# Band attention with GpSimd-weighed probabilities and the values as the loaded operand, on one Trainium2 core

## Chip, core and metric

The kernel runs on one core of one Trainium2 chip. The metric is the device time of one execution in microseconds (us), the median of several runs. TensorE (PE, with its weight loads as PEld), VectorE (DVE), ScalarE (ACT), GpSimd (POOL) and SyncE (SP) each work through an instruction stream of their own, in order, and wait for each other on semaphores.

## What is computed

The reference is a first transformer block, a second network of two layers behind it, 512 tokens and 1024 features throughout. The change touches only the band attention of the first block:

```python
def windowed_gqa(q, k, v, sink):       # 8 heads of 64 features, 2 heads of keys and values
    qb = q.reshape(b, nb, ATTN_BLOCK, N_KV_HEADS, GQA_GROUP, hd)
    kw, vw = band_keys(k), band_keys(v)            # the block of 128 before, its own, the one behind
    scores = jnp.einsum('bnqhgd,bnkhd->bhgqk'...) * (HEAD_DIM ** -0.5)
    scores = jnp.where(valid, scores, MASK_VALUE)  # |qpos - kpos| <= 128
    m = jnp.maximum(jnp.max(scores, axis=-1, keepdims=True), sink_b)
    e = jnp.exp(scores - m)
    p = e / (jnp.sum(e, axis=-1, keepdims=True) + jnp.exp(sink_b - m))
    o = jnp.einsum('bnhgqk,bnkhd->bnqhgd', p, vw)
...
merged = (sigmoid(g_attn) * (attn @ w_attn_proj) + sigmoid(g_conv) * (conv @ w_conv_proj))
x = x + merged @ w_out
```

Behind it stand the router, the experts and the second network, which the change leaves alone.

## The kernel before

Each engine's program is written out by hand, and its order is the order of execution. The attention is 32 **items**, one for each head and block `t` of 128 queries; an item has two key blocks (256 columns, `t` 0 and 3) or three (384 columns, `t` 1 and 2), 80 blocks in all. Every engine runs a loop over **steps**; in step `i`:

- PE does the scores of item `i` (`psS`, two banks), the transposes of item `i - 2` (`psT`), and the products of probabilities and values of item `i - 3` (`psO`), with the turned probabilities as the loaded operand and 65 columns of values moved, of which the last is ones and gives the sum of the probabilities. Every fp32 product of this kind stands in the trace as two passes.
- DVE adds the mask and takes the row's maximum (a custom instruction); after each four items it adds the sink, takes a reciprocal and writes the weighed outputs to `tok`.
- ACT takes `exp` of item `i` and of the sink, and copies the turned probabilities of item `i - 2` out of `psT`.

**Beside the loop.** At step 2 PE does a gate product of 24 matmuls (`gate_tile(3)`). From step 14 (`CONV_STEP`) it begins each step with four matmuls of the convolution's projection (`mergec`, psA, line 1904), 21 steps of them, 84 in all; the last 12 stand behind the loop. They need `conv_hi` (DVE, steps 3 to 6) and `conv_lo` (POOL). At the steps `WEIGHT_STEPS = (3, 4, 13, 15, 18, 21, 27, 33)` ACT rounds a weight piece to its high part, in the order of `MERGE_ORDER`: cp0, cp1, ap2, ap3, wo0 (first half), cp2, cp3, ap0; behind the loop come wo0 (second half) and ap1. POOL makes each low part (`split_weight`, line 1288) as soon as the high part is there, and has nothing else to do in the loop. DVE also has one addition and four reciprocals of a gate at steps 9 to 12, and a product of 128x512 for each finished `mergec`.

**Behind the loop** the outputs, tokens by features in `tok`, are turned by 16 transposes (line 1919), split in `attn_hi` (ACT) and `attn_lo` (DVE), and `mergea` multiplies them by the pieces ap0 to ap3, the first two outputs `m` = 0, 1 side by side (lines 1930 to 1932). `m` = 2 and 3 need the piece ap1. Then come `wo` and the rest.

**The pair attention** of the second network (lines 1714 to 1765, 1412, 3905 to 3927) is in the same kernel, at 815 to 895 us: there POOL weighs the probabilities before they are turned (line 1412) and the values are the loaded operand, 64 columns of them (line 1724).

## Time and profile before

| | |
|---|---|
| median of 3 runs | 1920.62 us (1920.11 to 1922.07) |
| the profiled execution | 1922.27 us, its span 1920.5 us |
| PE busy over the span | 1842.4 us, 96% |
| DVE, ACT, POOL busy | 1022.2, 826.5, 587.8 us |
| granted PE clock, mean | 0.989 |
| the band attention's loop | about 206.8 to 270.5 us |

An engine's busy time counts the instructions at work, so a PE that is busy is not necessarily at its peak: matmuls overlap, and the time from the start of one to the start of the next is what one costs. The chain that ended last says which work set the end.

### The profile page before, as it was taken

The page shows a single profiled execution, that of the slowest core. Times are in us where ns is not written, and L with a number is a line of the kernel's source. Part 1 is how long each engine was busy: PE and PEld are TensorE (multiplying, and loading weights), DVE is VectorE, ACT ScalarE, POOL GpSimd, SP SyncE. Part 2 cuts the span into 40 slices and gives each one's busy share as a digit, 9 for nine tenths or more (in the row PEclk, how much of TensorE's full clock was granted, in tenths as well). Part 3 has the DMA queues.
Part 4 walks back from the last instruction along what each step waited for, and adds up shares of the span by engine and source line. Part 5 has one row for each costly group of instructions (what it writes and reads, how often), then busy time and mean ns, then how long its engine had stood idle before and what let it go on. Part 6 is the DMA issues. An engine that isn't in the chain of part 4 may idle for free.

```text
span 1920.5 us, 27356 instructions
## 1 busy us (share of the span) xinstructions
PE 1842.4 (96%) x10538; PEld 1446.3 (75%) x10538; DVE 1022.2 (53%) x2005; ACT 826.5 (43%) x1566; POOL 587.8 (31%) x419
## 2 busy tenths in 40 slices
PE   8999999997878999999999999999999999999998
PEld 7878889842323777767888888889878888888886
DVE  3170442521111859663476676742577725767677
ACT  4123651311111533375544545353377645444543
POOL 3344431011110223356322223233055643232221
PEclk9999999999999999999999999999999999999999
DMA  7223404699999412120132223222203012233321
GB/s 241 93 92 116 144 1 154 249 392 419 420 420 377 157 45 88 36 97 25 64 128 92 88 88 116 97 99 67 45 2 89 2 44 88 88 128 109 115 88 44
DMA packets 86866, 252.04 MB, mean 131 GB/s; under 512 B 12212, under 2 KB 19700, under 8 KB 74448
## 3 DMA queue, kind: packets, MB, share of 16 engines
q1 hardware_dynamic: 81344, 238.79, 33.8%
q0 software_dynamic: 4592, 9.30, 1.3%
q8 instruction: 85, 1.39, 0.3%
q10 hardware_dynamic: 800, 2.20, 0.3%
q14 instruction: 45, 0.37, 0.1%
HBM read 241.89 MB, written 15.73 MB: 134 GB/s over the span
## 4 chain that ended last, share of the span: by engine, by line
PE 88%; DVE 4%; issue 3%; ACT 3%; DMA 2%; POOL 0%; ACTq 0%; DVEq 0%; POOLq 0%
PE psA L1599 42%; PE psS L2047 6%; PE psA L1642 3%; PE psA L2011 3%; PE psO L1829 2%; PE psT L1829 2%; PE psS L1829 2%; PE psO L2349 2%; PE psT L2399 2%; PE psA L1464 2%; DVE x L3076 1%; DMA big<-in_w_down_e 1%; PE psA L1778 1%; PE psS L2386 1%; PE psS L1642 1%
## 5 line engine op out<-in xcount | busy, mean ns | idle before, releaser
L1288 POOL TENSOR_TENSOR w_slot<-ring,w_slot 128x1024 fp32r<-128x1024 f32 (+1 forms) x81 | 214.1, 2658 | 523.2 <-ACT w_slot L2428 523.0
L1599 PE MATMUL psA<-hT_hi,w_slot 128*128 128x512 f32 x960 | 297.9, 389 | 0.0
L2428 ACT ACTIVATE w_slot<-ring 128x1024 fp32r<-128x1024 f32 (+2 forms) x183 | 196.8, 1086 | 163.2 <-DVE ring L3076 75.0
L1599 PEld LDWEIGHTS psA<-hT_hi,w_slot 128*128 128x128 f32 x960 | 180.2, 188 | 37.4
L1599 PE MATMUL psA<-hT_lo,w_slot 128*128 128x512 f32 x480 | 186.7, 389 | 0.0
L3076 DVE TENSOR_TENSOR w_slot<-ring,w_slot 128x1024 fp32r<-128x1024 f32 x98 | 119.9, 1224 | 116.0 <-ACT w_slot L2428 116.0
L3076 DVE TENSOR_TENSOR x<-psA,x 128x512 f32<-128x512 f32 (+1 forms) x186 | 117.1, 661 | 104.3 <-PE psA L1599 68.8
L1599 PE MATMUL psA<-w_slot,hid_part 128*128 128x512 f32 x672 | 161.4, 389 | 0.0
L2428 ACT ACTIVATE big<-psA 128x512 f32<-128x512 f32 (+5 forms) x135 | 62.3, 483 | 211.4 <-PE psA L1599 121.4
L1599 PEld LDWEIGHTS psA<-w_slot,hid_part 128*128 128x128 f32 x672 | 126.1, 188 | 26.2
L2428 ACT ACTIVATE scr<-scr,stat 128x384 f32<-128x384 f32 (+3 forms) x224 | 123.8, 554 | 18.7 <-DVE stat L4061 9.4
L1288 POOL TENSOR_TENSOR ring_lo<-ring,early_hi 128x1024 fp32r<-128x1024 f32 x34 | 82.5, 2430 | 123.7 <-ACT early_hi L2428 123.7
L1436 POOL TENSOR_SCALAR scr<-scr,stat,big 128x128 f32<-128x128 f32 (+3 forms) x128 | 77.5, 616 | 99.6 <-DVE stat L4028 99.4
L1599 PEld LDWEIGHTS psA<-hT_lo,w_slot 128*128 128x128 f32 x480 | 90.1, 188 | 18.6
L2428 ACT ACTIVATE hid_part<-scr 128x512 fp32r<-128x512 f32 x98 | 59.7, 625 | 97.7 <-DVE scr L3076 97.6
L3076 DVE TENSOR_TENSOR hid_part<-scr,hid_part 128x512 fp32r<-128x512 f32 x98 | 96.8, 1012 | 3.0 <-ACT hid_part L2428 1.8
L3076 DVE TENSOR_TENSOR big<-psA,small 128x512 f32<-128x512 f32 x32 | 20.6, 685 | 135.0 <-PE psA L1464 135.0
L2047 PE MATMUL psS<-ring,big 128*64 128x512 f32 x192 | 75.8, 686 | 15.5 <-issue 15.5
L2428 ACT ACTIVATE big<-psS 128x256 f32<-128x256 f32 (+3 forms) x26 | 8.4, 338 | 187.8 <-PE psS L2047 162.8
L1599 PE MATMUL psA<-hT_lo_early,early_hi 128*128 128x512 f32 x224 | 88.0, 393 | 0.0
L2428 ACT ACTIVATE big<-psT 128x384 f32<-128x384 f32 (+3 forms) x120 | 50.9, 424 | 51.6 <-PE psT L2399 33.1
L1599 PE MATMUL psA<-w_slot,hT_hi 128*128 128x256 f32 x384 | 70.1, 285 | 1.3 <-DVE big L1145 1.1
(542 smaller groups left out, 4425.7 us busy)
## 6 DMA issues: line engine op xcount, KB each, us to landing
ring<-in_mlp_w SPq DMA_DIRECT2D x32, 2048.0 KB, 8.1
ring<-in_w_in SPq DMA_DIRECT2D x8, 2048.0 KB, 8.0
ring<-in_w_gate_e SPq DMA_DIRECT2D x14, 1024.0 KB, 16.5
ring<-in_w_up_e SPq DMA_DIRECT2D x14, 1024.0 KB, 20.5
ring<-in_w_down_e SPq DMA_DIRECT2D x13, 1024.0 KB, 28.1
big<-in_w_down_e SPq DMA_DIRECT2D x12, 1024.0 KB, 26.6
ring<-in_ab_w_in SPq DMA_DIRECT2D x5, 2048.0 KB, 8.5
scr<-in_w_down_e SPq DMA_DIRECT2D x7, 1024.0 KB, 26.1
```

Of the source, the lines that this page charges most:

```text
L1288: nc.gpsimd.tensor_tensor(part(w_lo, c), raw_piece(c), part(w_hi, c).bitcast(F32), ALU.subtract)\
L1436: nc.gpsimd.tensor_scalar(at, at, fac[:, n_items + i:n_items + i + 1], gate3[:, it["t"], it["head"], 1 + it["branch"]:2 + it["branch"]], A ...
L1464: ins = pe.transpose(o[:, c * P:c * P + k], a, ident[0:k, 0:k])
L1599: ins = pe.matmul(o, a, b, start=(at == 1), stop=(at == 3 * len(terms)))
L1642: return pe.matmul(o[:, :], a[:, t * P:(t + 1) * P], b[:, k, :], start=(not h and at == 0), stop=(h == 1 and at == 3 * HALF - 1))
L1829: ins = pe.matmul(KEPT_BANK[q][t][:, :], a[:, k, at], b[:, k, :], start=(not e and k == 0 and a is hi and b is wh), stop=(e == LAST - 1 an ...
L2011: ins = pe.matmul(o[at:at + ROWS, :], ehidT[:, p, k * P + at:k * P + at + ROWS], dn[(2 * b + half) % UNITS][:, k, part * 512:(part + 1) * ...
L2047: ins = pe.matmul(psS[p][at:at + ROWS, :].rearrange("p (h n) -> p h n", h=2), xT[:, p, k, at:at + ROWS], gu[(2 * b + half) % UNITS][:, k], ...
L2349: ins = pe.matmul(o[HD * g:HD * (g + 1), at:at + P], v2[:, b, branch, g, 0:HD], pt[g][:, b * P:(b + 1) * P], start=(it["first"] and not br ...
L2399: ins = pe.transpose(psT[k % 2][:, b * P:(b + 1) * P], probs[k % PROBS][:, b * P:(b + 1) * P], ident)
L2428: return nc.scalar.activation(o, i, f, **kw)
L3076: return nc.vector.tensor_tensor(o, a, b, op)
```

## The change

The 32 items are reordered: pairs of heads side by side (`hp`), and for each pair the four blocks `t`, so that the sizes go 2, 2, 3, 3, 3, 3, 2, 2 key blocks in each group of eight. The outputs of a pair come as features by tokens, head `2 hp` in partitions 0 to 63 and head `2 hp + 1` in 64 to 127 of one bank, with the values as the loaded operand (128x64) and 128 columns of turned probabilities moved. No turn of the outputs is left behind the loop. The probabilities are weighed before they are turned: ACT's `exp` accumulates the sums, DVE adds the sink and takes the reciprocals of two items, POOL multiplies. The lags grow: transposes at step `i - 5`, values at `i - 8` (every second step), and the loop has 40 steps. All 96 matmuls of `mergec` are in it. POOL, too, now does its low parts step by step.

```diff
+BAND_TURN, BAND_VALUES, BAND_PROBS, BAND_TURNED = 5, 8, 7, 4
@@ POOL
-            for m in range(4):
-                pool.wait_ge(conv_in_hi, m + 1)
-                nc.gpsimd.tensor_tensor(conv_lo[:, m, :], conv[:, m, :], conv_hi[:, m, :].bitcast(F32), ALU.subtract)\
-                    .then_inc(conv_in_lo, 1)
-            for c in range(SPLIT_AT["cp"], SPLIT_AT["ai"]):
+            def beside_band(step):
+                if 4 <= step < 8:
+                    m = step - 4
...
+                if step in WEIGHT_STEPS:
+                    split_weight(SPLIT_AT["cp"] + WEIGHT_STEPS.index(step))
+            for i in range(n_band):
+                beside_band(i + 3)
+                pool.wait_ge(band_weighed, i // 2 + 1)
+                at = narrow[i % BAND_PROBS][:, 0:items[i]["n"]]
+                nc.gpsimd.tensor_scalar(at, at, fac[:, i:i + 1], ones[:, 0:1], ALU.mult, ALU.mult).then_inc(band_normed, 1)
+            for c in range(SPLIT_AT["cp"] + len(WEIGHT_STEPS), SPLIT_AT["ai"]):
                 split_weight(c)
@@ PE
+            def band_values(k):
+                it = items[k]
+                o, at = psO[it["hp"] % 2], slice(it["t"] * P, (it["t"] + 1) * P)
...
+                for b, kb in enumerate(it["blocks"]):
+                    for half in range(2):
+                        ins = pe.matmul(o[HD * half:HD * (half + 1), at], v1[:, kb, it["hp"] // 2, 0:HD],
+                                        band_turned[(k - 1 + half) % BAND_TURNED][:, b * P:(b + 1) * P], ...
+                    k = i - BAND_TURN
+                    if 0 <= k < n_band:
+                        pe.wait_ge(band_normed, k + 1)
+                    k = i - BAND_VALUES
+                    if 0 <= k < n_band and k % 2:
+                        for half in range(2):
+                            pe.wait_ge(band_copied[half], k // 2 + 1)
+                        band_values(k)
-            attention(0, n_band, conv_gates)
-            pe.wait_ge(masked, n_band)
-            for c in range(4):
...
-                for t in range(NT):
-                    ins = pe.transpose(attn_bank(c)[:, t * P:(t + 1) * P], tok[:, t, c * P:(c + 1) * P], ident)
+            band_attention(conv_gates)
-            for k0 in (0, 2):
-                pe.wait_ge(merge_in_hi, k0 + 2)
+            for some in (range(3), (3,)):
+                pe.wait_ge(merge_in_hi, some[-1] + 1)
+                pe.wait_ge(merge_in_lo, some[-1] + 1)
@@ ACT
+                        A(at, at, ACT.Exp, bias=negm[:, i:i + 1], scale=-1.0, accum_out=sums[:, i:i + 1]).then_inc(probs_ready, 1)
+                    k = i - BAND_VALUES - 1
+                    if 0 <= k < n_band - 1 and k % 8 == 7:
+                        act.wait_ge(values_ready, k // 2 + 1)
+                        A(band_raw[:, k // 8, :], psO[k // 8 % 2][:, :], ACT.Copy).then_inc(band_out, 1)
+            for c in range(3):
+                A(attn_hi[:, c, :], band_raw[:, c, :], ACT.Copy).then_inc(merge_in_hi, 1)
+            act.wait_ge(values_ready, n_band // 2)
+            A(attn_hi[:, 3, :], psO[1][:, :], ACT.Copy).then_inc(merge_in_hi, 1)
             split_weight(MERGE_AT["wo0", 1])
-            for c in range(4):
-                act.wait_ge(attn_turned, c + 1)
...
+            split_weight(MERGE_AT["ap", 1])
@@ DVE
+            def weigh_band(i):
+                both = slice(i - 1, i + 1)
+                dve.wait_ge(probs_ready, i + 1)
+                link(tt(sums[:, both], sums[:, both], esink[:, both], ALU.add))
+                nc.vector.reciprocal(fac[:, both], sums[:, both]).then_inc(band_weighed, 1)
+                    if 2 <= i < n_band + 2 and i % 2:
+                        weigh_band(i - 2)
+                    k = i - BAND_TURN - 1
+                    if 0 <= k < n_band and k % 2:
+                        dve.wait_ge(turned, k + 1)
+                        nc.vector.tensor_copy(band_turned[k % BAND_TURNED][:, 0:n], psT[k % 2][:, 0:n]).then_inc(band_copied[1], 1)
+                    meanwhile(i)
```

**First place: POOL at the start of the loop.** Before, in this order: the four low parts of the convolution, then the pieces cp0, cp1 (`early_hi`), ap2, ap3, wo0.

```order
L1309 TENSOR_TENSOR conv_lo<-big,conv_hi 128x512 x4
L1288 TENSOR_TENSOR ring_lo_109<-ring,early_hi_114 128x4x256
L1288 TENSOR_TENSOR ring_lo_109<-ring,early_hi_113 128x4x256
L1288 TENSOR_TENSOR ring_lo_108<-ring,ap_hi_86 128x4x256
L1288 TENSOR_TENSOR ring_lo_108<-ring,ap_hi_87 128x4x256
L1288 TENSOR_TENSOR ring_lo_110<-ring,wo_hi_88 128x8x256
```

Now, on the same engine at the same place; `TENSOR_SCALAR` is the weighing of an item.

```order
L1265 TENSOR_TENSOR ring_lo_109<-ring,early_hi_114 128x4x256
L1298 TENSOR_SCALAR scr<-scr,stat,const 128x256
L1289 TENSOR_TENSOR conv_lo<-big,conv_hi 128x512
L1265 TENSOR_TENSOR ring_lo_109<-ring,early_hi_113 128x4x256
L1298 TENSOR_SCALAR scr<-scr,stat,const 128x256
L1289 TENSOR_TENSOR conv_lo<-big,conv_hi 128x512
L1298 TENSOR_SCALAR scr<-scr,stat,const 128x384
L1289 TENSOR_TENSOR conv_lo<-big,conv_hi 128x512
L1298 TENSOR_SCALAR scr<-scr,stat,const 128x384
L1289 TENSOR_TENSOR conv_lo<-big,conv_hi 128x512
L1298 TENSOR_SCALAR scr<-scr,stat,const 128x384 x2
```

The six 128x512 and 128x1024 subtractions stand between the weighings of items 0 to 4; items 5 to 9 follow, then the piece ap2, items 10 and 11, ap3, items 12 to 14, and wo0 ahead of item 15.

**Second place: the end of PE's loop.** Before: the last values, eight transposes of `tok`, the last `mergec` (12 matmuls, of which two rows stand here for all), eight more transposes, and the first of `mergea`.

```order
L1573 MATMUL psO<-big 128x65 x2
L1919 MATMUL psS<-const,tok 128x128 x8
L1599 MATMUL psA<-conv_hi,early_hi_113 128x512
L1599 MATMUL psA<-conv_lo,early_hi_113 128x512
...
L1919 MATMUL psT<-const,tok 128x128 x8
L1930 MATMUL psA<-attn_hi,early_hi_114 128x512
```

Now: the last four matmuls of `mergec`, the values of the last two pairs, and the first of `mergea`.

```order
L1889 MATMUL psA<-conv_hi,ring_lo_109 128x512
L1889 MATMUL psA<-conv_hi,early_hi_113 128x512
L1889 MATMUL psA<-conv_lo,early_hi_113 128x512
L1889 MATMUL psA<-conv_hi,ring_lo_109 128x512
L1537 MATMUL psO<-tok,big 64x128 x10
L1904 MATMUL psA<-attn_hi,early_hi_114 128x512
```

The 12 matmuls moved from between the turns into the loop, and the turns are gone.

**Third place: ACT at the end of the loop.** Before: the copy of the last turned probabilities, wo0's second half, two high parts of the attention, the piece ap1 (`early_hi_113`), the other two.

```order
L2428 ACTIVATE big<-psT 128x256
L2428 ACTIVATE wo_hi_89<-ring 128x2048
L2428 ACTIVATE attn_hi<-psS 128x512 x2
L2428 ACTIVATE early_hi_113<-ring 128x1024
L2428 ACTIVATE attn_hi<-psT 128x512 x2
```

Now both weight pieces stand behind all four high parts:

```order
L2402 ACTIVATE tok<-psT 128x256
L2402 ACTIVATE attn_hi<-tok 128x512 x3
L2402 ACTIVATE attn_hi<-psO 128x512
L2402 ACTIVATE wo_hi_89<-ring 128x2048
L2402 ACTIVATE early_hi_113<-ring 128x1024
```

## Rows read from the trace of the kernel before

**Rows 1.** Busy time per stretch: length, engines, granted PE clock, DMA share, GB/s.
```profile
212.78:232.92 20.14, 18.97 (x141) 17.09 (x140) 14.51 (x42) 18.03 (x45) 12.47 (x8) 1.00 0.91 314
232.92:275.26 42.34, 42.13 (x274) 37.65 (x274) 18.75 (x62) 27.41 (x62) 18.30 (x6) 1.00 0.00 1
```
**Rows 2.** PE in time order: start, busy, line, tiles, count; three steps, and mergea's third output.
```profile
256.30 0.51 PE L1552 MATMUL psS<-band_k,band_q 128*128 128x384 f32 x2
256.65 0.49 PE L1561 MATMUL psT<-const,scr 128*128 128x128 f32 x3
256.97 0.78 PE L1573 MATMUL psO<-big,scr 128*128 128x65 f32 x6
257.56 0.47 PE L1904 MATMUL psA<-conv_hi,ring_lo 128*128 128x512 f32 x1
...
258.56 0.40 PE L1552 MATMUL psS<-band_k,band_q 128*128 128x256 f32 x2
...
236.00 0.38 PE L1561 MATMUL psT<-const,scr 128*128 128x128 f32 x2
236.22 0.56 PE L1573 MATMUL psO<-big,scr 128*128 128x65 f32 x4
236.59 0.48 PE L1904 MATMUL psA<-conv_lo,early_hi 128*128 128x512 f32 x1
...
280.93 0.40 PE L1599 MATMUL psA<-attn_hi,early_hi 128*128 128x512 f32 x1
```
**Rows 3.** The chain that ended last, in the pair attention: start, length, what.
```profile
840.83 0.81 PE psO L1724 x12
845.20 1.68 PE psO L1724 x28
```
**Rows 4.** POOL in order of time, 214 to 244 us; in brackets idle time and releaser.
```profile
216.23 1.28 POOL L1309 TENSOR_TENSOR conv_lo<-big,conv_hi 128x512 fp32r<-128x512 f32 x1 [0.36 <-DVE conv_hi L3499]
220.89 4.89 POOL L1288 TENSOR_TENSOR ring_lo<-ring,early_hi 128x1024 fp32r<-128x1024 f32 x2
239.31 4.63 POOL L1288 TENSOR_TENSOR ring_lo<-ring,wo_hi 128x2048 fp32r<-128x2048 f32 x1 [4.11 <-ACT wo_hi L2428]
```
**Rows 5.** The pair attention's weighing on POOL by form: count, busy, mean ns, idle.
```profile
L1412 POOL TENSOR_SCALAR scr<-scr,stat,const 128x384 f32<-128x384 f32 x14 | 9.1, 662 | 10.9 <-DVE stat L3905 10.9
L1412 POOL TENSOR_SCALAR scr<-scr,stat,const 128x256 f32<-128x256 f32 x14 | 7.6, 554 | 11.4 <-DVE stat L3905 11.4
```
**Rows 6.** ACT in order of time: step 3; in the pair attention an accumulating exp.
```profile
214.35 1.04 ACT L2428 ACTIVATE early_hi<-ring 128x1024 fp32r<-128x1024 f32 x1
...
841.49 0.61 ACT L2428 ACTIVATE scr<-scr,stat 128x384 f32<-128x384 f32 x1
842.01 0.18 ACT L2428 ACTIVATION_READ_ACCUMULATOR scr<-scr,stat 128x1 f32 x1
```
**Rows 7.** DVE in time order: steps 9 to 11, the end of attn_lo, a pair attention copy.
```profile
222.99 0.57 DVE L3080 TENSOR_SCALAR big<-big 128x512 f32<-128x512 f32 x1
223.59 0.95 DVE L3505 RECIPROCAL big<-big 128x128 f32<-128x128 f32 x1
224.57 0.62 DVE L3245 CUSTOM_DVE_ANT_0 scr<-psS,const,small 128x384 f32<-128x384 f32 x1
...
225.12 0.95 DVE L3505 RECIPROCAL big<-big 128x128 f32<-128x128 f32 x1
...
275.85 1.29 DVE L3076 TENSOR_TENSOR attn_lo<-psT,attn_hi 128x512 fp32r<-128x512 f32 x2 [0.95 <-ACT attn_hi L2428]
...
840.43 0.56 DVE L3927 COPY big<-psT 128x384 f32<-128x384 f32 x1 [0.86 <-PE psT L1758]
```
**Rows 8.** Busy time per stretch in the expert stage: an idle spell of PE, and behind it.
```profile
524.00:526.30 2.30, 0.00 (x0) 0.00 (x0) 0.00 (x0) 0.19 (x1) 1.01 (x1) 1.00 0.98 406
526.00:532.00 6.00, 5.63 (x19) 2.14 (x20) 0.00 (x0) 0.00 (x0) 0.00 (x0) 0.72 1.02 424
```
**Rows 9.** SP's own waits, 190 to 340 us: total, times, longest.
```profile
SPq L1267 <- PE psA L1599: 110.1, 2, 83.9
```

More of the change, by code:

```diff
@@ L658, in build @@
         block = ctx.enter_context(nc.Block())
-        items, groups, ending = [], [], {}
-        def tok_part(t, h):
-            return tok[:, t, h * HD:(h + QUAD) * HD].rearrange("p (j d) -> p j d", d=HD)
-        def close_group(**what):
-            kind = items[-1]["kind"]
-            size = 1 if kind == "cmp" else QUAD
-            first = len(items) - size
-            for k in range(first, len(items)):
-                items[k].update(group=len(groups), place=k - first)
-            quads = sum(g["kind"] != "cmp" for g in groups)
-            parts = sum(g["kind"] in ("band", "pair") for g in groups)
-            adds = sum(g["adds"] for g in groups)
-            ending[len(items) - 1] = len(groups)
-            groups.append(dict(kind=kind, first=first, end=len(items), quad=quads + 1, part=parts + 1, add=adds + 1,
-                               **what))
         band, causal = cst("band"), cst("causal")
-        for g in range(2):
+        items = []
+        for hp in range(4):
             for t in range(NT):
@@ L1895, in conv_gates @@
                 first = 4 * (step - CONV_STEP)
-                for at in range(first, first + 4) if 0 <= first < 12 * (KD - 1) else ():
+                for at in range(first, first + 4) if 0 <= first < 12 * KD else ():
                     m, k, which = at // 12, at % 12 // 3, at % 3
@@ L3232, in rope @@
                     tt(x2, t3, t4, ALU.add).then_inc(signal, 1)
-            def attention(first, count, meanwhile=None):
-                for i in range(first, first + count + 6):
-                    if first + 5 <= i and i - 5 in ending:
-                        weigh(ending[i - 5])
-                    if i < first + count:
+            def weigh_band(i):
[3 more added lines that the diff above has]
+                nc.vector.reciprocal(fac[:, both], sums[:, both]).then_inc(band_weighed, 1)
@@ L3245, in attention @@
                         nc.vector.tensor_tensor_reduce(
-                            out=band_S[i % 2][:, 0:it["n"]], in0=psS[i % 2][:, 0:it["n"]], in1=it["mask"], scale=-1.0,
-                            scalar=floor, op0=ALU.add, op1=ALU.min, accum_out=negm[:, i:i + 1]).then_inc(masked, 1)
-                    if first + 4 <= i and i - 4 in ending:
-                        total(ending[i - 4])
-                    if first + 5 <= i and i - 5 in ending:
-                        finish(ending[i - 5])
```

167 lines of the change are left out of this document (59 added, 108 removed).

## Prediction

> **What bounds the kernel now.** I read the busy times of each stretch first, then PE's timeline step by step, then the chain that ended last, the idle times of POOL and ACT, and SP's waits. By its first matmuls of `mergec` in step 16 the loop falls into two stretches. In steps 2 to 15 (212.78 to 232.92 us) ACT is busy 18.03 of 20.14 us and PE matmuls overlap [rows 1]: PE has little to do there and goes at the pace of the chain scores, mask, exp, turn, copy. From step 16 to the first product of `mergea` (42.34 us) PE is at work for 42.13 us [rows 1]: here each matmul that is taken away counts, and each wait of PE too. In this stretch POOL works for 18.30 us in 6 instructions and nobody in the loop waits for it [rows 1]. SP's next weights wait for PE's products behind `mergea`, 110.1 us in two waits [rows 9], so what the band attention gains or loses shifts the expert stage whole. The profiled execution took 1922.27 us with a span of 1920.5, 1.65 above the median of the runs, 1920.62; I work out a difference and add it to that median. The reader is to see that the change lightens the engine that bounds the second stretch, and puts an engine that was off the path, POOL, with DVE ahead of it, into PE's chain in both.
>
> **What PE gains.** Starts of rows, one to the next, give the costs: three transposes 0.32 us, two 0.22; values of three blocks 0.59 us (6 passes), of two 0.37 (4 passes) [rows 2]. In the new form a group of 12 passes takes 0.81 us and one of 28 takes 1.68 [rows 3], so a pass costs (1.68 - 0.81)/16 = 0.054 us and a group 0.16 on top; a pair with three blocks is 12 passes, 0.81 us, one with two is 8 passes, 0.59. Over all 32 items that is 16 x 0.59 + 16 x 0.37 = 15.4 us before and 8 x 0.81 + 8 x 0.59 = 11.2 after, a gain of 4.2. The 16 turns behind the loop, at 0.11, are another 1.7. The 12 matmuls of `mergec` that enter the loop cost what they did.
>
> The 0.16 us for each group has a rule beside it. The Trainium skill (TensorEngine Tiling (Array Packing), Key Properties) says that a change of tiling mode drains the engine, which speaks against this change, since PE now goes to 64-column tiles and back 16 times. The rows agree with it: without the fixed part the pairs would cost 8 x 0.65 + 8 x 0.43 = 8.6 us, with it 11.2.
>
> From step 16 on, the stretch that PE bounds, the ledger is: values, before items 13 to 31 (8 of three blocks, 11 of two), 8 x 0.59 + 11 x 0.37 = 8.8; after, the pairs from item 8 on (6 and 6), 8.4, so -0.4. Turns -1.7. Transposes: the longer lag leaves 53 blocks to do where 44 were left, +1.0. Sum **-1.1**. The gain of the other items falls in the first stretch, where PE waits in any case.
>
> **What the start loses.** Up to step 5 the new loop needs nothing of POOL. ACT ends exp of item 2 at about 214.75 (now 384 columns and an accumulator) and the high part of cp0 (1.04, [rows 6]) at 215.8. POOL then has, in its new order: cp0 2.45 (4.89 for two) [rows 4], item 0 0.55 [rows 5], that is 218.8; conv_lo 1.28 [rows 4], cp1 2.45, item 1 0.55: 223.1; conv_lo, item 2 (0.66, [rows 5]): 225.0; the same for items 3 and 4: 227.0 and 228.9; item 5: 229.6. PE transposes item k in step k + 5, and the scores of item k + 6 stand behind that: what waits behind the waiting transpose are all further scores, so DVE and ACT too.
>
> DVE then has its own queue at the gate's reciprocals. The scores of item 9 are there at about 227.75. Step 9: mask 0.4 (256 columns), sink and reciprocal of two items 0.4 (bounds from the old 128x4 pair: 0.3 to 0.5), copy of turned probabilities 0.5 (0.56 busy, [rows 7]), addition 0.6, reciprocal 0.97: 230.6. Step 10: mask 0.55, reciprocal 0.97: 232.1. Step 11: mask 0.55, weighing 0.4, copy 0.5, reciprocal 0.97: 234.5. Step 12: mask 0.55: item 12 is masked at 235.1 [rows 7]. ACT: sink 0.2, exp 0.52 and accumulator 0.19 [rows 6], 236.1; then, at its step 13, the high part of ap2: 237.1. POOL does the low part, 2.45, ahead of item 10: 239.6, and item 10 (0.66): 240.25. PE, at step 15, waits there: transposes 0.33, values of a pair of two blocks 0.59, and step 16 starts at 241.15 instead of 232.92: **+8.2**. Bounds: if DVE's queue were hidden, POOL alone (items 6 to 9 at 0.55 from 229.6, ap2, item 10) reaches 234.9 and step 16 starts at 235.8, +2.9; if neither held PE, its own work in steps 2 to 15 (scores 4.2, transposes 27 x 0.11, values 2.8, eight matmuls of `mergec` 2.0) would be 12 of the 20.1 us, -8.2. I take the upper value, since each of its terms has a row.
>
> **What the middle loses.** wo0 is a piece of 4.63 us. In the trace step 18 starts at 236.59 and POOL ends that piece at 239.31 + 4.63 = 243.94, 7.35 later [rows 2, 4]; nobody waits. Now item 15 stands behind it, 0.55 more: 7.9 us after the start of step 18. PE wants it in step 20: step 18 1.0 (four `mergec` matmuls, 257.56 to 258.56) + 0.35 + 0.33, step 19 1.0 + 0.35 + 0.22 + 0.81, step 20 1.0 + 0.35, sum 5.4 [rows 2]. PE waits **+2.5**. The pieces of 2.45 us (steps 15, 21, 27, 33) fit by the same count: ready 1.9 + 2.45 + 0.66 = 5.0 after the step's start.
>
> **What the end loses.** Let T be the end of the last `mergec` matmul. PE does two pairs of values (0.81 + 0.59, about 1.35) and wants `attn_lo` 0 to 2. DVE takes the last `mergec` product first (0.7 with its wait), then three subtractions at 0.65 (1.29 for two, [rows 7]): T + 2.75. Wait **+1.4**. ACT reaches the fourth high part at T + 1.5, ends it at T + 2.1, wo0's second half 1.9: T + 4.0; POOL 4.63, then ap1 2.45: T + 11.1. PE does `mergea` 0 and 1 from T + 2.75 in 280.93 - 275.26 = 5.67 us [rows 1, 2], T + 8.4, and waits for ap1 until T + 11.1: **+2.7**. Before, the piece ap1 had three us to spare, as wo0's second half was rounded ahead of the turns' copies.
>
> **Clock.** After PE had idled through at least 2.3 us (524.0 to 526.3) at full clock, its granted clock over the six us behind was 0.72 [rows 8]: part of them at the level of 1.2 GHz in place of 2.4, a loss of 6 x 0.28 = 1.7 us for a PE that is dense. In the new start PE idles for 4 us between steps 5 and 6 and 3 us in step 15. The first spell falls where PE waits anyway. Bounds 0 and 5 us (three spells); I take **+0.9**, half a spell, because the waits that follow hide part of it.
>
> **Sum**: 8.2 - 1.1 + 2.5 + 1.4 + 2.7 + 0.9 = +14.6 us, rounded for small overlaps to +14: 1934.6 us. Costed at nothing: ACT's accumulator (0.19 an item) and the three copies `band_raw`, under ACT's idle 15 us of the second stretch (42.34 - 27.41, [rows 1]); DVE's copies in the second stretch, where it is busy 18.75 of 42.34. If that cover were gone in the start, ACT's 6 us of accumulators would come in part.
>
> **Rivals.**
> 1. *PE alone sets the pace* (the faster side). Five steps between scores and transposes cover POOL and DVE, and no wait for `band_normed` shows. Then the start gains up to 8.2, the rest is -1.1 + 1.4: about -8, 1912.6 us. For it: POOL's weighing keeps up in the pair attention and POOL's total (18.3 + 12.5 us before, 19 more now) fits in 62 us. Against: the order in which that work stands. It decides if item 10 is weighed by about 231 us; POOL's queue alone ends at 234.9. 14 in 100.
> 2. *The waits hold only in part*: DVE's reciprocals are hidden, POOL's queue stays: +2.9 in place of 8.2, one or two of the later waits, sum +5 to +9, about 1928. 17 in 100.
> 3. *The start's loss and the gains cancel*: the start at +2.9 and no wait in the middle and none for ap1: within 4 us. 10 in 100.
> 4. *The clock falls three times and stays low through steps 14 to 17*: +5 in place of 0.9, +19, 1939.5 us. 12 in 100.
> 5. My forecast, +9 to +17: 47 in 100.
>
> **How the numbers follow.** No change is within 0.2% (3.8 us), which is about what a measurement of this kernel can tell. Slower by more: 17 + 12 + 47 = 76 in 100; same 10; faster 14. The range leaves out the faster cases and the far end of the fourth: 1917 to 1942; the forecast's own range is 1929.6 to 1937.6.
>
> **What would show it.** In the new profile: PE's transposes wait for POOL's weighing, longest before items 1 (about 4 us), 10 and 15; the first `mergec` matmul of step 16 starts near 241; a group of 12 value passes takes 0.8 us on the chain; POOL has almost no idle time from 216 to 231; DVE's mask of item 12 starts near 234.5; PE waits 1.4 us for `attn_lo` and 2.7 us for the low part of ap1; the expert stage starts 14 us later and is as long as before. I am wrong if POOL idles in the start, if PE's scores do not queue behind the transposes, or if the granted clock is low for long.

## The result and the profile after

The changed kernel took **1937.7 us** (median of 4 runs, 1937.55 to 1938.88), the kernel before 1920.36 (4 runs, 1920.09 to 1922.07): a ratio of 1.009, 95% interval 1.0078 to 1.0102. It is 17.3 us slower; the prediction was 14 slower, 1934.6, within 1917 to 1942. The profiled execution took 1937.55 us with a span of 1935.8 (before 1922.27 and 1920.5).

The first view is the busy time per stretch again, now cut at the same places of the program as in [rows 1]: step 2 to step 16, to the first product of `mergea`, to its third output, to the first product of `wo`.

```profile
211.03:240.85 29.82, 18.15 (x104) 13.22 (x103) 19.87 (x56) 17.52 (x52) 20.31 (x20) 0.77 0.62 212
240.85:286.62 45.77, 42.08 (x295) 32.98 (x294) 25.74 (x73) 26.29 (x71) 25.59 (x25) 1.00 0.00 1
286.62:294.66 8.04, 5.83 (x24) 4.42 (x24) 3.23 (x3) 1.96 (x2) 6.89 (x2) 1.00 0.01 2
294.66:314.29 19.63, 18.54 (x73) 14.62 (x73) 13.27 (x21) 4.43 (x7) 0.00 (x0) 0.91 0.00 0
```

The same view of the kernel before for the last two stretches:

```profile
275.26:280.93 5.67, 5.67 (x25) 4.61 (x25) 2.38 (x4) 1.04 (x3) 2.76 (x2) 1.00 0.00 1
280.93:298.97 18.04, 16.95 (x73) 13.38 (x72) 13.06 (x21) 4.42 (x7) 0.00 (x0) 1.00 0.01 1
```

With [rows 1] that is a ledger in four terms: +9.7 (29.82 for 20.14), +3.4 (45.77 for 42.34), +2.4 (8.04 for 5.67) and +1.6 (19.63 for 18.04), sum +17.1. In the second stretch PE was at work for 42.13 of 42.34 us, and now for 42.08 of 45.77: the bound of that stretch has become a chain with gaps. Step 2 itself began 1.75 us earlier in this execution (211.03 for 212.78), which is nothing of the change (in the executions below it begins at 211.0 to 213.0), so the spans differ by 15.3.

PE's waits from 205 to 320 us (total, times, longest), and where they lie in PE's order of time:

```profile
PE psT L1559 <- POOL scr L1298: 10.2, 6, 4.0
PE psT L1559 <- DVE tok L3234: 3.3, 3, 2.1
PE psA L1584 <- POOL ring_lo L1265: 2.2, 1, 2.2
PE psA L1904 <- DVE attn_lo L3049: 1.4, 1, 1.4
```

```profile
217.38 0.69 PE L1559 MATMUL psT<-const,scr 128*128 128x128 f32 x2 [3.96 <-POOL scr L1298]
221.63 0.69 PE L1559 MATMUL psT<-const,scr 128*128 128x128 f32 x2 [3.14 <-POOL scr L1298]
...
228.12 1.12 PE L1537 MATMUL psO<-tok,big 128*64 128x128 f32 x8
229.18 1.01 PE L1551 MATMUL psS<-band_k,band_q 128*128 128x384 f32 x2
...
239.78 0.55 PE L1559 MATMUL psT<-const,scr 128*128 128x128 f32 x3 [1.20 <-POOL scr L1298]
240.26 0.66 PE L1537 MATMUL psO<-tok,big 128*64 128x128 f32 x8
240.85 0.50 PE L1889 MATMUL psA<-conv_hi,ring_lo 128*128 128x512 f32 x1
...
247.97 0.88 PE L1537 MATMUL psO<-tok,big 128*64 128x128 f32 x12
248.78 0.50 PE L1889 MATMUL psA<-conv_hi,early_hi 128*128 128x512 f32 x1
...
252.47 0.41 PE L1559 MATMUL psT<-const,scr 128*128 128x128 f32 x2 [2.14 <-DVE tok L3234]
...
294.66 0.50 PE L1584 MATMUL psA<-attn_hi,early_hi 128*128 128x512 f32 x1 [2.21 <-POOL ring_lo L1265]
```

The reader is to see the transposes (L1559) wait for the weighing (L1298) before items 0, 1 and 10, those of item 15 wait at 252.47 (step 20), and the third output of the merge wait for ap1. A group of 12 value passes costs 0.81 us from its start to the next start (247.97 to 248.78), one of 8 costs 0.59 (240.26 to 240.85). At 228.12 the same group of 8 costs 1.06 (to 229.18): TensorE's granted clock was 0.50, its level of 1.2 GHz. Stretches with their granted clock (the third number from the end):

```profile
218.00:228.00 10.00, 4.98 (x20) 3.59 (x18) 5.47 (x16) 3.93 (x14) 10.00 (x11) 0.50 1.06 371
...
228.00:230.00 2.00, 2.00 (x12) 1.45 (x12) 1.29 (x3) 0.59 (x3) 1.22 (x2) 0.50 1.06 375
...
250.00:252.00 2.00, 0.34 (x2) 0.01 (x1) 1.97 (x3) 0.00 (x0) 2.00 (x2) 1.00 0.00 0
...
296.00:298.00 2.00, 2.00 (x7) 1.52 (x6) 1.15 (x2) 0.63 (x1) 0.00 (x0) 0.50 0.00 0
```

POOL in the start and at wo0's piece, where [rows 4] has the kernel before:

```profile
214.16 2.35 POOL L1265 TENSOR_TENSOR ring_lo<-ring,early_hi 128x1024 fp32r<-128x1024 f32 x1 [10.45 <-ACT early_hi L2402]
216.51 0.81 POOL L1298 TENSOR_SCALAR scr<-scr,stat,const 128x256 f32<-128x256 f32 x1
217.29 1.27 POOL L1289 TENSOR_TENSOR conv_lo<-big,conv_hi 128x512 fp32r<-128x512 f32 x1
218.53 2.34 POOL L1265 TENSOR_TENSOR ring_lo<-ring,early_hi 128x1024 fp32r<-128x1024 f32 x1
220.86 0.72 POOL L1298 TENSOR_SCALAR scr<-scr,stat,const 128x256 f32<-128x256 f32 x1
...
247.06 4.58 POOL L1265 TENSOR_TENSOR ring_lo<-ring,wo_hi 128x2048 fp32r<-128x2048 f32 x1 [1.79 <-ACT wo_hi L2402]
```

And DVE beside it, which holds what the prediction had not seen:

```profile
214.90 1.63 DVE L3049 TENSOR_TENSOR stat<-stat,small 128x2 f32<-128x2 f32 x1
...
218.94 2.21 DVE L3449 CAST conv_hi<-big 128x512 fp32r<-128x512 f32 x1
...
227.19 0.16 DVE L3049 TENSOR_TENSOR stat<-stat,small 128x2 f32<-128x2 f32 x1
...
248.40 3.25 DVE L3049 TENSOR_TENSOR stat<-stat,small 128x2 f32<-128x2 f32 x1
```

The add of sink and sums is 128x2, and takes 0.16 us at 227.19. At 214.90 it ends at 216.53, and POOL's subtraction that began at 214.16 ends at 216.51; at 248.40 it ends at 251.65, and POOL's piece of wo0 at 251.64; the cast at 218.94 (0.42 us elsewhere) ends at 221.15, and POOL's second piece at 220.87. VectorE is held until POOL's instruction is through. The kernel before did not meet this at its sums, for it read them from PSUM; its add took 0.16 us in the midst of a subtraction of POOL:

```profile
219.66 1.27 POOL L1309 TENSOR_TENSOR conv_lo<-big,conv_hi 128x512 fp32r<-128x512 f32 x1 [0.50 <-DVE conv_hi L3499]
```

```profile
220.28 0.16 DVE L3076 TENSOR_TENSOR stat<-psO,small 128x4 f32<-128x4 f32 x1
```

The Trainium skill (SBUF — State Buffer, SBUF: two separate sides) says that VectorE and GpSimd share a port pair under an exclusive lock, which a VectorE operation with two SBUF inputs, or in a two-port mode, needs, and that the loser blocks for the whole instruction. The trace agrees: the adds end within 0.02 us of POOL's instruction, and the add with one input from PSUM is not held.

### The profile page after: what moved, and what is told of

It is laid out like the page before. It is cut to its first block, busy times and chain, and to the rows that moved or that the text cites. A ratio compares the mean times of both kernels' runs of the same rounds, so it can differ in the third digit from the quotient of the medians.

```text
span 1935.8 us, 27372 instructions
## 1 busy us (share of the span) xinstructions
PE 1843.6 (95%) x10522; PEld 1437.6 (74%) x10522; DVE 1040.3 (54%) x2029; ACT 826.2 (43%) x1585; POOL 607.5 (31%) x451
## 4 chain that ended last, share of the span: by engine, by line
PE 87%; DVE 5%; issue 3%; ACT 3%; POOL 2%; DMA 0%; ACTq 0%; DVEq 0%; POOLq 0%
PE psA L1584 41%; PE psS L2021 6%; PE psA L1627 3%; PE psA L1985 3%; PE psO L1814 2%; PE psT L1814 2%; PE psS L1814 2%; PE psO L2323 2%; PE psT L2373 2%; PE psA L1452 2%; DVE x L3049 1%; PE psA L1763 1%; PE psS L1627 1%; PE psS L2360 1%; PE psT L1743 1%
## 5 line engine op out<-in xcount | busy, mean ns | idle before, releaser
L3049 DVE TENSOR_TENSOR ring<-ring 128x1024 f32<-128x1024 f32 x56 | 68.4, 1221 | 1.0
```

Source lines behind the costliest of these rows:

```text
L3049: return nc.vector.tensor_tensor(o, a, b, op)
```

## The experiments

All are the changed kernel with edits. They were timed in 5 rounds beside the kernel before (1920.4 to 1921.4 us in the four sessions), and their single executions spread over 1 to 5 us, so each is read by its stretches too: from the scores of step 2 to the first `mergec` product of step 14, from there to the first `mergea` product, from there to the first product of `wo`, in the profiled execution. What a sum lies above that of the kernel before agrees with what the median lies above it within 1.7 us.

```
                     2 to 14   14 to merge   to wo    sum     median   ratio to before (95%)
before                15.90      46.58       23.71    86.19   1920.4
the change            24.04      51.55       27.67   103.26   1937.7   1.0090 (1.0078, 1.0102)
e1_start              21.08      51.55       26.20    98.83   1934.7   1.0070 (1.0057, 1.0084)
e2_end                24.04      53.47       24.11   101.62   1936.4   1.0079 (1.0065, 1.0093)
e4_order              24.25      49.40       26.74   100.39   1936.6   1.0082 (1.0068, 1.0096)
e6_noweigh            20.12      51.09       26.17    97.38   1932.5   1.0059 (1.0046, 1.0073)
e5_add                24.20      52.57       27.72   104.49   1938.3   1.0090 (1.0074, 1.0105)
e8_quarters           24.39      52.84       26.17   103.40   1936.7   1.0082 (1.0069, 1.0096)
e9_startall           20.75      52.28       27.73   100.76   1935.0   1.0073 (1.0059, 1.0087)
e7_all                21.28      51.40       25.60    98.28   1932.0   1.0058 (1.0044, 1.0072)
e11_clock             23.80      52.87       27.67   104.34   1938.6   1.0089 (1.0073, 1.0104)
e10_spread            16.73      50.72       24.08    91.53   1926.4   1.0035 (1.0021, 1.0049)
e12_spread_noweigh    19.18      48.74       24.11    92.03   1924.7   1.0020 (1.0011, 1.0030)
e13_fine              16.89      47.76       24.11    88.76   1923.1   1.0011 (1.0002, 1.0020)
```

**cp0 and cp1 later (e1_start).**

```
-WEIGHT_STEPS = (3, 4, 13, 15, 18, 21, 27, 33)
+WEIGHT_STEPS = (7, 10, 13, 15, 18, 21, 27, 33)
```

> The change's kernel (1937.7 us) with one edit: the pieces cp0 and cp1 are split at steps 7 and 10 instead of 3 and 4, on ScalarE and on GpSimd, so that GpSimd's two subtractions of 2.35 us no longer stand ahead of the weighing of items 0 and 1. Theory A (GpSimd's queue ahead of the first weighings is what delays the start): the transposes of items 0 and 1 wait some 2.3 us less each, the clock falls for a shorter stretch or not at all, step 16 starts 4 to 6 us earlier against step 2, and the kernel takes 1931.5 to 1934. Theory B (VectorE and ScalarE's rows of the gates and masks set the pace of the first steps, GpSimd only ends last): the waits move to the transposes of items 5 to 8, where the two subtractions now stand, and the kernel takes 1936 to 1938.

The start fell by 3.0 us and the time by as much: less than A (4 to 6), more than B. The waits for POOL ahead of items 0 and 1 shrank from 3.96 and 3.14 to 0.42 and 1.27 us, those ahead of items 2 and 3 grew by 1.1 together, and a new one of 2.86 us came ahead of item 4, for VectorE's copy:

```profile
223.92 1.73 DVE L3049 TENSOR_TENSOR stat<-stat,small 128x2 f32<-128x2 f32 x1
```

```profile
226.33 0.90 PE L1559 MATMUL psT<-const,scr 128*128 128x128 f32 x3 [2.86 <-DVE tok L3234]
```

The copy stands behind an add held until POOL's cp0, 223.29 and 2.34 us long, ended. So POOL's subtractions cost the start twice: by what is queued behind them on POOL, and by what they hold on VectorE.

**The second half of wo0 earlier (e2_end).**

```
+                elif step == 35:
+                    act.wait_ge(scores_ready, n_band)
+                    split_weight(MERGE_AT["wo0", 1])
...
-            split_weight(MERGE_AT["wo0", 1])
             split_weight(MERGE_AT["ap", 1])
```

> The change's kernel with one edit: ScalarE rounds the second half of wo0 at step 35, in its idle time between the copies of items 28 and 30, instead of after the four copies of the outputs; GpSimd's subtraction of 4.6 us then follows the weighing of item 31 (near 281) and no longer stands ahead of the low part of ap1. Theory A (that queue made the wait of 2.21 us ahead of the third output of the merge, and the wait let the clock fall to 0.50 from 295.5 to 298.8): the wait is gone and the clock stays, together 3.5 to 4 us less, 1933.7 to 1934.5. Theory B (the clock falls here anyway, from the wait of 1.4 us ahead of it): 2.2 us less, 1935.3 to 1936. Theory C (the wait is passed on to wo0): 1937 to 1938.

A's mechanism holds: no wait for ap1, no fall of the clock behind it, the merge to wo is back from 27.67 to 24.11 us. But the time fell by 1.3 us only, to 1936.4, between B's range and C's. POOL's piece now held VectorE's first subtraction for `attn_lo` (2.51 us for three, in place of 1.89), which made that wait 2.06 us in place of 1.44. And in this execution the wait of step 20, long as before, was followed by a clock of 0.50 from 254 to 256, which the change's own was not: 1.3 us in the middle. The same idle time may or may not cost a fall, so a part of it can't be put to the edit.

**Both halves of wo0 behind ap1 (e4_order).**

```
 MERGE_ORDER = [("cp", 0), ("cp", 1), ("ap", 2), ("ap", 3), 
-               ("wo0", 0), ("cp", 2), ("cp", 3), ("ap", 0), ("wo0", 1), ("ap", 1),
+               ("cp", 2), ("cp", 3), ("ap", 0), ("ap", 1), ("wo0", 0), ("wo0", 1),
```

The other pieces keep their steps; behind the loop ScalarE rounds ap1, then both halves of wo0.

> The change's kernel with the order of the split pieces changed: both halves of wo0 come after ap1, so that neither subtraction of 4.6 us on GpSimd stands in the pair steps or ahead of the merge. Theory A (the first half costs the middle 2 to 2.5 us, by the transposes of items 14 to 17, the second half costs 2.2 us of wait and 1.5 us of clock): 5.5 to 6.5 us less, 1931.2 to 1932.2. Theory B (in the middle the wait for VectorE's copies takes its place, since VectorE's add of 3.25 us was only late with GpSimd): only the end counts, 1933.5 to 1934.5. VectorE's add of 128x2 at the sums of items 14 and 15 takes 0.16 us instead of 3.25 by both. Theory C (wo0 comes too late for its own products, which start near 314): a wait ahead of wo, 1936 or more.

The middle fell by 2.15 us, which is the term of wo0's first half. At the end nothing was gained beyond 0.9: the wait for ap1 was gone and one of 2.40 us for VectorE stood in its place, for the sum of the merge, an add of two SBUF tiles:

```profile
293.71 4.31 DVE L3048 TENSOR_TENSOR tok<-big 128x512 f32<-128x512 f32 x1
```

```profile
287.81 9.66 POOL L1265 TENSOR_TENSOR ring_lo<-ring,wo_hi 128x2048 fp32r<-128x2048 f32 x2
```

It takes 0.69 us where POOL rests. Here it began in POOL's second piece of 4.8 us and was over 0.55 us after that piece, at 298.02. The time, 1936.6, is in C's range, but not by C's wait ahead of `wo`. The clock stayed at 1.00 behind this wait.

**The outputs not weighed (e6_noweigh).** This kernel leaves the division by the sums out.

```
-                pool.wait_ge(band_weighed, i // 2 + 1)
-                at = narrow[i % BAND_PROBS][:, 0:items[i]["n"]]
-                nc.gpsimd.tensor_scalar(at, at, fac[:, i:i + 1], ones[:, 0:1], ALU.mult, ALU.mult).then_inc(band_normed, 1)
...
-                        pe.wait_ge(band_normed, k + 1)
+                        pe.wait_ge(probs_ready, k + 1)
```

> The change's kernel without the 32 weighings on GpSimd: the probabilities are turned as they come from ScalarE and the outputs of the band attention are not divided by their sums. All else stays, GpSimd's subtractions too. Theory A (the loaded operand, the order of values and the copies cost nothing; the loss is the weighing and its place in GpSimd's queue): the transposes wait for nothing of GpSimd, the start loses its 9.7 us of delay and gains the 1 to 8 us by which TensorE has less to do; 1920 to 1926, with the waits at the end and their clock (some 4 us) still in it. Theory B (a good part of the loss is in the deeper pipeline, five steps to the transposes and eight to the values, and in VectorE's and ScalarE's rows): 1930 or more.

B. With all 32 weighings gone the kernel is still 12 us slower than the kernel before, and the start is 4.2 us longer than there. PE now waits for VectorE's and ScalarE's copies (5.7 and 2.5 us), and VectorE for POOL: its add at 215.95 took 1.64 us, its casts of `conv_hi` 1.37 and 2.17. So the weighing is the smaller part, 5.2 of 17 us. The time is B's; its cause, the deeper pipeline, is not shown by it, and e10_spread below, which keeps the pipeline and moves POOL's subtractions, gains 11.3.

**The add with one SBUF tile (e5_add).**

```
-                link(tt(sums[:, both], sums[:, both], esink[:, both], ALU.add))
+                for k in (i - 1, i):
+                    done = ts(sums[:, k:k + 1], sums[:, k:k + 1], esink[:, k:k + 1], op0=ALU.add)
+                link(done)
```

> The change's kernel with VectorE's add of sink and sums, one instruction that reads two tiles of SBUF (128x2), written as two that read one tile and take the sink's term as a scalar (128x1). Theory A (VectorE is held by GpSimd's long subtraction because both read two tiles of SBUF): the add at items 14 and 15, which took 3.25 us in the change's trace and ended with GpSimd's piece of wo0, and that at items 2 and 3, which took 1.63 us, now take 0.1 to 0.2 us each although GpSimd's pieces still run beside them; the cast of conv_hi (2.21 us) stays held. For the kernel that is worth little alone, since the weighing of items 2 and 15 stands behind the same piece on GpSimd: 1936 to 1937.7. Theory B (the add waits for something else, or any instruction of VectorE on SBUF is held): the two still take 1.6 and 3.2 us, and the time is 1937 to 1938.

```profile
215.59 0.33 DVE L3053 TENSOR_SCALAR stat<-stat,small 128x1 f32<-128x1 f32 x2
216.04 1.55 DVE L3451 CAST conv_hi<-big 128x512 fp32r<-128x512 f32 x1
...
249.22 0.33 DVE L3053 TENSOR_SCALAR stat<-stat,small 128x1 f32<-128x1 f32 x2
```

```profile
214.86 2.46 POOL L1265 TENSOR_TENSOR ring_lo<-ring,early_hi 128x1024 fp32r<-128x1024 f32 x1 [10.46 <-ACT early_hi L2402]
...
247.87 4.60 POOL L1265 TENSOR_TENSOR ring_lo<-ring,wo_hi 128x2048 fp32r<-128x2048 f32 x1 [1.62 <-ACT wo_hi L2402]
```

A, for the mechanism: in the midst of both pieces the two adds take 0.33 us together, while the cast right behind the first is held again. For the time it is worth nothing, since the weighing stands behind the same pieces: in step 20 PE now waited 1.92 us for POOL in place of 2.14 for the copy, and behind it the clock was 0.50 from 254 to 256. The time, 1938.3, is just above both ranges.

**wo0's first half in quarters (e8_quarters).**

```
+                if 18 <= step < 22:
+                    split_part(MERGE_AT["wo0", 0], step - 18, 4)
```

> The change's kernel with GpSimd's subtraction for the first half of wo0 (4.58 us in one instruction) written as four of a quarter each, one before each of the weighings of items 15 to 18. Theory A (that one piece costs the middle 2 to 2.5 us, by the weighing behind it and by VectorE's add that is held beside it): the stretch from step 14 to the merge falls by 2 us or more from its 51.55, VectorE's add is held for 1.2 us at most, and the kernel takes 1935.2 to 1935.8. Theory B (the same 4.6 us of GpSimd are only spread, and each quarter makes a small wait): 1937 to 1938.

The middle did not fall (52.84), as B had it, by a way that neither theory named; the time, 1936.7, lies between the two ranges. The wait of step 20 was gone; in step 22 PE waited 2.55 us for VectorE's copy. The add there met the last quarter and cp2 right behind it:

```profile
252.41 3.67 DVE L3062 TENSOR_TENSOR stat<-stat,small 128x2 f32<-128x2 f32 x1
...
256.20 0.42 DVE L3247 COPY tok<-psT 128x256 f32<-128x256 f32 x1
```

```profile
252.48 1.28 POOL L1274 TENSOR_TENSOR ring_lo<-ring,wo_hi 128x512 fp32r<-128x512 f32 x1
253.73 2.33 POOL L1265 TENSOR_TENSOR ring_lo<-ring,early_hi 128x1024 fp32r<-128x1024 f32 x1
256.39 1.30 POOL L1311 TENSOR_SCALAR scr<-scr,stat,const 128x384 f32<-128x384 f32 x2 [0.33 <-DVE stat L3225]
```

It was held through both, to 256.08, and did not slip in between. In this case POOL was not late itself: it waited for VectorE at 256.39, and VectorE's hold alone made PE wait. Behind that wait the clock fell (0.79 in 256 to 258, 0.50 in 258 to 260).

**The start with three edits (e9_startall)**: cp0 and cp1 at steps 7 and 10, the add as above, and VectorE's work on the gate later.

```
-                if step == 9:
+                if step == 25:
...
-                if 9 <= step < 9 + NT:
+                if 25 <= step < 25 + NT:
```

> The kernel of the run before it in the study with cp0 and cp1 at steps 7 and 10 (1934.7 us), and two edits more: the add as in the run on the add, and VectorE's four reciprocals and the add of the convolution's gate at steps 25 to 28 instead of 9 to 12. Theory A (in the first steps VectorE is what is late: its adds were held for 1.49, 1.22, 0.83 and 1.73 us by GpSimd's subtractions, and four reciprocals of 0.95 us stand between its masks and copies): the transposes no longer wait 2.9 us for VectorE's copy, step 14 starts 4 us earlier or more against the 21.1 us after step 2, the clock falls for 2 to 4 us instead of 10, and the kernel takes 1930 to 1931.5. Theory B (GpSimd's queue is again what is late): 1933.5 to 1935.

B: 1935.0. The waits for VectorE fell to 0.4 us and those for POOL rose to 9.9: VectorE was free, and POOL's 15 us of work ahead of item 8 were late on their own. **All edits together (e7_all)**, the three of the start, both halves of wo0 in quarters, and its second half rounded at step 34:

> All edits together: cp0 and cp1 at steps 7 and 10, the add with a scalar, the gate's reciprocals at steps 25 to 28, both halves of wo0 subtracted in four parts each, the second half of wo0 rounded on ScalarE at step 34 and subtracted behind item 31's weighing, ahead of the low part of ap1. Theory A (the losses lie in three separate places and add up): 6 us less at the start, 2.2 in the middle, 2 to 3.5 at the end, 1925.5 to 1927.5, still slower than the kernel before it by 5 to 7 us, for the start of the pipeline. Theory B (the change itself costs nothing more once these are gone): 1921 or less. Theory C (a loss mended in one place comes back as the next wait): 1929 or more.

C: 1932.0, and PE waited 2.5 us for `attn_lo`, since POOL's quarters held its first part.

**Plain matmuls in the waits (e11_clock).**

```
+                    for _ in range({5: 10, 6: 6, 7: 3, 8: 2}.get(i, 0)):
+                        pe.matmul(psO[1][:, :], band_k[:, 0, 0, 0:P], band_k[:, 0, 0, :], start=True, stop=True)
```

> The change's kernel with 21 plain matmuls of 512 columns on TensorE, into a bank that is free then, ahead of the waits of the transposes of items 0 to 3 (10, 6, 3 and 2 of them; some 5 us at the full clock, in stretches in which TensorE waits for GpSimd for 8 us). Theory A (the clock falls because TensorE idles there, and the fall is what the start lost above the forecast): the granted clock stays at 1.00 from 216 to 231 or falls for 4 us at most, the score, transpose and value matmuls of steps 9 to 13 run at the full rate, step 14 starts 1.5 to 2.5 us earlier than the 24.0 after step 2, and the kernel takes 1935 to 1936.5. Theory B (GpSimd's queue alone sets the start, the matmuls are hidden at either clock): step 14 starts within 0.6 us of 24.0, 1937 to 1938.5, whatever the clock does.

B by its numbers: step 14 at 23.8. But the test did not make its case, for the clock held only where PE waits, and fell just where PE became dense:

```profile
226.00:228.00 2.00, 0.88 (x9) 0.51 (x7) 1.54 (x6) 0.79 (x3) 2.00 (x3) 1.00 1.08 386
228.00:230.00 2.00, 2.00 (x13) 1.57 (x13) 1.33 (x2) 0.49 (x1) 1.34 (x3) 0.53 1.09 387
230.00:232.00 2.00, 2.00 (x15) 1.59 (x16) 1.85 (x4) 0.89 (x3) 0.00 (x0) 0.62 0.05 16
```

It shows that the clock kept at 1.00 to 228 us brought step 14 forward by 0.24 us, while POOL's queue ran some 0.15 us later than in the change. What the low clock costs from 228 to 231 stays a reading.

POOL was later because here VectorE came first, by 0.03 us: its cast ran unheld, and POOL's piece took 2.60 us in place of 2.34. In the change POOL's piece began first, and the cast took 2.21.

```profile
218.58 0.42 DVE L3451 CAST conv_hi<-big 128x512 fp32r<-128x512 f32 x1
```

```profile
218.61 2.60 POOL L1265 TENSOR_TENSOR ring_lo<-ring,early_hi 128x1024 fp32r<-128x1024 f32 x1
```

**POOL's work spread (e10_spread, and e12_spread_noweigh without the weighing).** The add and the gate's steps are those of the three edits; the order of the pieces is now cp0, cp1, ap2, ap3, cp2, wo0's first half, cp3, ap0, ap1, wo0's second half, and POOL takes each half of wo0 in quarters.

```
-WEIGHT_STEPS = (3, 4, 13, 15, 18, 21, 27, 33)
+WEIGHT_STEPS = (11, 15, 17, 19, 21, 23, 27, 33)
...
-                if 4 <= step < 8:
-                    m = step - 4
+                if step in (6, 8, 10, 12):
+                    m = (6, 8, 10, 12).index(step)
```

> GpSimd's work spread by the step at which each piece is needed: its four subtractions for conv_lo at steps 6, 8, 10 and 12, cp0 at 11, cp1 at 15, ap2 and ap3 at 17 and 19, cp2 at 21, the first half of wo0 in four parts at 23 to 26, cp3 at 27, ap0 at 33, then ap1 and last the second half of wo0 in four parts; ScalarE's roundings at the same steps; the add with a scalar and the gate's reciprocals at 25 to 28 as before. Theory A (GpSimd had 15 us of work, 5.1 of conv_lo, 4.7 of cp0 and cp1, 5.2 of weighing, queued ahead of the weighing of item 8, and that queue is the start's loss): step 14 starts 17 to 18.5 us after step 2 instead of 24.0 (15.9 in the kernel before), the clock falls for 2 us or less, the third output of the merge waits for nothing, and the kernel takes 1922 to 1925.5. Theory B (the pipeline's fill and the lowered clock cost the same wherever GpSimd's work stands): step 14 not before 20.5 us and 1929 or more.

> The kernel with GpSimd's work spread, and without the 32 weighings (the outputs of the band attention are not divided by their sums). Theory A (what is left of the loss is GpSimd's load and the weighing's place between ScalarE and the transposes): 2 to 5 us less than with the weighing, 1918 to 1921. Theory B (what is left is the rest of the change: the deeper pipeline and the end): within 1.5 us of the run with the weighing.

The start is 16.73 us against 15.90 before, the end 24.08 against 23.71: A for both, and the kernel is 11.3 us faster than the change, just above A's range (1926.4). 4.1 us stay in the middle. Without the weighing the spread kernel takes 1924.7, 1.7 less; its start was longer in the profiled execution (19.18, with a clock of 0.62 and 0.53 in 216 to 220 and 220 to 224), its middle 2.0 shorter. That is between A's 2 to 5 and B's 1.5, and the two intervals of the ratio overlap: once its neighbours stand right the weighing costs 2 us or less, and more can't be said. Like e6_noweigh, this kernel leaves the division out.

**Finer still (e13_fine).** On e10_spread: cp0 in two halves (rounded at step 10), conv_lo at steps 6, 8, 9 and 11, the gate's reciprocals further apart, and the first part of `attn_lo` ahead of the last `mergec` product.

```
-                if 25 <= step < 25 + NT:
+                if step in (22, 25, 28, 31):
...
+                if step in (10, 12):
+                    split_part(MERGE_AT["cp", 0], step // 12, 2)
...
+                if m == KD - 1 and (step - CONV_STEP) % 3 == 0:
+                    dve.wait_ge(turned, n_band)
+                    attn_low(0)
```

> The kernel with GpSimd's work spread (1926.4 us), finer: cp0 in two halves at steps 10 and 12, conv_lo at 6, 8, 9 and 11, the gate's four reciprocals at steps 22, 25, 28 and 31 (its add at 18) instead of 25 to 28, and the first part of attn_lo ahead of the last product of the convolution on VectorE. Theory A (the waits that are left are of single long instructions: 1.98 us for item 9 behind cp0 with the fall of the clock after it, some 1.2 us of TensorE's idle time at 256 to 264 where VectorE has four reciprocals in a row, 1.4 us for attn_lo): 1.5 to 3 us less, 1923.4 to 1925; the stretch from step 14 to the merge is 49.5 us or less (50.7 with the work spread, 46.6 in the kernel before), and what then is left of it, 3 us, is TensorE's own work and GpSimd's. Theory B (each wait comes back at the next piece): 1926 to 1928. By neither does it reach the kernel before, 1920.4.

A, and more: 1923.1 us (11 runs, 1921.25 to 1925.81) beside 1921.39, a ratio of 1.0011. The middle is 47.76 us. With GpSimd's work in these places the new form costs 0.1% more than the old one (interval 0.02% to 0.2%): it beats the change by 14.6 us, and the kernel before stays the fastest.

```profile
211.68:228.57 16.89, 12.28 (x79) 8.49 (x78) 11.91 (x50) 13.12 (x43) 13.89 (x17) 0.90 0.95 326
228.57:276.33 47.76, 45.93 (x319) 35.89 (x319) 29.84 (x95) 29.51 (x81) 32.76 (x33) 1.00 0.05 18
276.33:300.44 24.11, 22.84 (x96) 17.90 (x97) 15.81 (x23) 6.99 (x9) 7.85 (x5) 1.00 0.00 1
```

## Why the prediction came out as it did

- **What bounds the kernel, and that the expert stage shifts whole**: held. The 1600 us from 320 on before, and those from 335.3 on now, 15.3 later, both hold 8943 matmuls, with PE at work for 1534.94 and 1536.61 us.
- **What PE gains, -1.1**: the prices held, groups of 12 and 8 passes at 0.81 and 0.59 us as worked out from the pair attention, and the ledger over them was not complete. From step 16 on PE's two waits (2.14 and 1.44) are 3.58 us where the stretch lost 3.43, and its busy time went from 42.13 to 42.08, so PE gained next to nothing. From start to start, waits left out, the entries in PE's timeline are: values 8.79 us before and 8.27 now, turns 1.84 and none, transposes 4.77 and 5.98. That is -1.15, as forecast. The term failed in two entries that the working put at nothing. Scores went from 4.67 to 5.30: in three steps the transposes behind them began 0.2 us late. The 88 matmuls of `mergec` went from 22.06 to 22.64: they stand in two groups more, and the first of a group costs 0.31 to 0.34 us in place of 0.23.
- **The start, +8.2**: measured +9.7, the largest miss. POOL's queue came out as forecast: item 3 weighed 14.3 us after step 2 (forecast 227.0 - 212.78 = 14.2), item 4 at 16.2 (16.1). The order of VectorE's work held too, but it ran late. The mask of item 9 began 15.75 us after step 2 (226.78), 0.8 later than the working had it (227.75 - 212.78 = 14.97). From there to the mask of item 12 VectorE worked for 6.3 us, 0.5 less than the 6.8 of the working, and idled for 0.99 before the mask of item 10, at 230.32. Both delays have PE ahead of them, whose transposes, values and scores ran at the low clock. The rest is 0.2 us of PE between item 10's weighing and step 16. The named times (item 12 masked near 234.5, step 16 at 241.15) read 234.11 and 240.85, and that only since step 2 began 1.75 us earlier: counted from step 2 they are 1.4 and 1.5 late. The longest wait was that of item 0 (3.96), with item 1 at 3.14, where item 1 had been named with 4.
- **The middle, +2.5**: 2.14 of wait in step 20, and 2.15 less when wo0's piece is moved away (e4_order). The profile names VectorE's copy for it, not POOL: item 15 was weighed at 252.2, and the copy, behind the add held to 251.65, was over then too. Two delays end together, one that I had and one that I had not. Either makes most of the wait by itself: with the add free (e5_add) POOL made 1.92 us of it.
- **The end, +1.4 and +2.7**: 1.44 and 2.4 (the wait itself 2.21). Both places right; moving the piece took the second away (e2_end).
- **The clock, +0.9**: too small. I read 2.5 us for it: 1.0 in the start, from VectorE's idle time, and 1.5 behind the wait for ap1, where eight products from 295.46 to 298.81 cost 0.42 us each in place of 0.23. The prediction had looked for the fall in the start and in step 15, where PE waited 1.20 us and not 3, and had none at the end. It is also the least certain term: the wait of 2.14 us in step 20 did not lower the clock here, nor did one of 2.40 in e4_order, and waits of 2.12 (e2_end) and 1.92 (e5_add) did.
- **The rivals**: the first, that the pipeline covers POOL and PE sets the pace, needed item 10 weighed by about 231 us; it was weighed at 239.7. With POOL's work spread and cut finer the waits for it fell from 10.2 to 4.7 us and the time to 1923.1, and still not to 1912.6: that rival priced a start of -8.2, and the best one measured, to step 14, is +0.8.

So the sign and the places were right and the sum 3 us too small: 1.5 in the start (1.0 of it read as the clock), 1.0 in PE's ledger, 1.5 in the clock at the end and 0.6 that was rounded off, less the 0.6 by which the terms of the middle and the end were too high and the 0.9 that stood for the clock. One cause was missing from the working, the hold of VectorE by POOL. It hides inside the measured terms, because in most places POOL's own queue was late by the same instruction, and it showed as soon as an experiment moved that queue away (e1_start, e4_order, e8_quarters). Freeing the adds alone (e5_add) gained nothing; how much of the +17.3 the hold made by itself was not separated.

## What to carry to other kernels

When work is put on an engine that was off the critical path, the first question is not whether its total fits but which long instruction stands ahead of each short one that others wait for: spreading the same subtractions by the step that needs them, with the add and the gate's reciprocals changed too, gave back 11 of 17 us, and a finer cut of both queues 3 more. The add and the gate were worth nothing where the subtractions stood close (1935.0 with them, 1934.7 without). In this kernel a small add that moved from PSUM to SBUF operands on VectorE came to stand behind GpSimd's instructions too, and a 128x2 add then cost up to 3.7 us. Each edit that kept the result gave 3 us at most by itself, and most brought up the next wait, so such losses are judged by the set of edits, not one by one.

## What the runs showed of the hardware

- VectorE's add of two SBUF tiles (0.16 us) and its cast from SBUF to SBUF (0.42) are held by GpSimd's subtraction until it ends: 1.63, 2.21, 3.25 and 3.67 us; a 128x512 add of 0.69 us took 4.31. Two of GpSimd's subtractions back to back held it through both. Not held were the add that takes one SBUF tile and a scalar (0.33 for two), the reciprocal, masks that read PSUM, and copies from PSUM.
- The hold works the other way too: a cast that began 0.03 us ahead of GpSimd's subtraction took 0.42 us, and the subtraction 2.60 in place of 2.34 (e11_clock).
- GpSimd's short weighing holds it too, for what is left of it: the add at 223.19 took 0.28 us and ended at 223.47 with the weighing of item 2 (222.81, 0.66).
- The granted clock fell from 1.00 to 0.50 in the long wait of the start, PE idle for 4 us (0.76 in 216 to 218 us, 0.50 from 218), and behind idle time of 2.5 us (e8_quarters), 2.2 (the change, 0.50 in 296 to 298), 2.1 (e2_end) and 1.9 (e5_add). It stayed at 1.00 behind 2.1 us in the change (250 to 254) and behind 2.4 us in e4_order (296 to 302). In all but the first PE was dense on both sides.
